# Value products of two attention tiles in every second slot, ahead of the transposes

**Trace summary.** The page is one execution under the profiler, slowest core; times in us unless marked ns, Lnnn a source line. Parts: engine busy times, 40 slices in busy tenths (PEclk is TensorE's granted clock), DMA queues, the critical chain, the costliest instruction groups (busy, mean ns, idle before and its releaser), DMA issues.

```text
span 1193.0 us, 20318 instructions; the slowest of 8 cores (1180.1 to 1193.0 us)
## 1 busy us (share of the span) xinstructions
PE 1036.2 (87%) x6352; PEld 478.6 (40%) x6352; DVE 683.2 (57%) x897; ACT 585.6 (49%) x1064; POOL 404.0 (34%) x431
## 2 busy tenths in 40 slices
PE   3687887989799888789999997996999988969996
PEld 1243333444344433344444443443444443434442
DVE  2276586849864465378696547655666573253301
ACT  3365545654554545346656554446665642263211
POOL 0034453133344465333333445550233453200003
PEclk9888999999999998899999999997999999979998
DMA  8913696877574848933755364461232413923431
GB/s 176 244 38 80 150 176 110 280 148 171 117 147 99 169 105 215 247 111 109 205 138 181 93 156 126 162 242 73 106 107 71 142 54 115 291 106 129 154 142 71
DMA packets 29864, 171.65 MB, mean 144 GB/s; under 512 B 4288, under 2 KB 4288, under 8 KB 16192
## 3 DMA queue, kind: packets, MB, share of 16 engines
q1 hardware_dynamic: 23184, 129.32, 32.3%
q0 software_dynamic: 6576, 41.03, 20.9%
HBM read 173.62 MB, written 37.75 MB: 177 GB/s over the span
## 4 chain that ended last, share of the span: by engine, by line
PE 59%; DVE 14%; DMA 11%; issue 8%; ACT 5%; POOL 1%; DVEq 1%; POOLq 0%; ACTq 0%; SPq 0%
PE pd L481 16%; PE pd L486 14%; PE pd L463 7%; DVE RR L722 5%; PE pt L417 4%; PE pd L452 3%; PE pd L471 3%; DMA WS<-w_down 3%; PE pd L476 3%; PE po L431 3%; PE pz L406 3%; DMA WS<-w_gb 3%; DMA WS<-w_in 2%; PE pd L455 2%; DMA ATB<-x 2%
## 5 line engine op out<-in xcount | busy, mean ns | idle before, releaser
L722 DVE TENSOR_TENSOR_SCAN RR<-pz,RR,MSK 128x512 f32<-128x512 f32 x192 | 235.6, 1269 | 107.8 <-ACT pz L538 103.6
L826 POOL TENSOR_TENSOR AA<-RR 128x1024 bf16<-128x1024 f32 (+3 forms) x160 | 265.9, 1662 | 8.6 <-DVE RR L722 2.4
L481 PE MATMUL pd<-H,WS 128*128 128x512 bf16 x1024 | 237.2, 388 | 9.9 <-ACT H L567 5.2
L486 PE MATMUL pd<-WS,ATB 128*128 128x512 bf16 x1024 | 235.8, 384 | 5.5 <-DMA WS<-w_down 5.5
L538 ACT ACTIVATE pz<-pz 128x512 f32<-128x512 f32 (+3 forms) x320 | 151.4, 514 | 130.8 <-PE pz L406 130.5
L481 PEld LDWEIGHTS pd<-H,WS 128*128 128x128 bf16 x1024 | 97.8, 99 | 131.4 <-issue 23.3
L545 ACT ACTIVATE AS<-pt 128x1024 bf16<-128x1024 bf16 (+3 forms) x160 | 143.9, 900 | 6.6 <-PE pt L417 6.5
L781 DVE TENSOR_TENSOR ATB<-pd,HB 128x512 bf16<-128x512 f32 x128 | 87.3, 688 | 103.0 <-ACT HB L603 98.1
L603 ACT ACTIVATE HB<-pd 128x512 f32<-128x512 f32 x128 | 76.4, 597 | 141.4 <-PE pd L481 127.3
L486 PEld LDWEIGHTS pd<-WS,ATB 128*128 128x128 bf16 x1024 | 96.0, 98 | 121.0 <-issue 11.6
L463 PE MATMUL pd<-HT,WS 128*128 128x512 bf16 x512 | 124.4, 397 | 17.8 <-DMA WS<-w_gb 13.1
(11 more groups left out here) (92 smaller groups left out, 954.4 us busy)
## 6 DMA issues: line engine op xcount, KB each, us to landing
WS<-wbf SPq DMA_DIRECT2D x54, 1024.0 KB, 6.0
wbf<-WS SPq DMA_DIRECT2D x22, 1024.0 KB, 8.7
WS<-wbf SPq DMA_DIRECT2D x20, 768.0 KB, 5.6
WS<-w_up POOLq DMA_DIRECT2D x12, 1024.0 KB, 10.4
WS<-w_down POOLq DMA_DIRECT2D x12, 1024.0 KB, 11.1
WS<-w_gb POOLq DMA_DIRECT2D x12, 768.0 KB, 10.5
X<-x SPq DMA_DIRECT2D x16, 512.0 KB, 9.4
out<-X SPq DMA_DIRECT2D x16, 512.0 KB, 8.4
```

The lines of the kernel that those rows point to most:

```text
L481: i = e.matmul(bank(u), wblk(u, 8 * (a % 4) + k), H2[:, k, :], start=k == 0, stop=k == 7)
L486: i = e.matmul(bank(u), AT[:, 8 * (j % 4) + f, a * 128:(a + 1) * 128], wblk(u, 4 * f, 512), start=j % 4 == 0 and f == 0, stop=j % 4 == 3 a ...
L722: e.tensor_tensor_scan(out=r[:, hd, c0 + 1:513], data0=PZ[(2 * n + hd) % 3][:, c0:512], data1=MSK[:, 0:512 - c0], initial=1.0 if t["diag"] ...
L826: e.tensor_tensor(out=AA[n % 3][:, :, c0:512], in0=r[:, :, c0:512], in1=r[:, :, c0 + 1:513], op=ALU.subtract).then_inc(su_d, 1)
```

**Timings so far.**

| | before |
|---|---|
| measured time, median of 3 runs | 1195.67 us (1194.49 to 1196.3) |
| profiled execution, span of the slowest core | 1193.0 us |
| mean granted TensorE clock, slowest core | 0.953 |
| busy: TensorE, VectorE, ScalarE, GpSimd | 87%, 57%, 49%, 34% |
| chain that ended last: TensorE, VectorE, DMA, issue | 59%, 14%, 11%, 8% |
| score products waiting for a scan (L406) | 36.5 us, 23 times |
| value products waiting for the eviction of their output (L431) | 4.0 us, 7 times |

**Task.**

```python
z = jnp.einsum('bhqd,bhkd->bhqk', qb, kb).astype(jnp.float32) * scale
mask = jnp.arange(t1)[None, :] < jnp.arange(t0, t1)[:, None]
log_1mb = jnp.where(mask, jax.nn.log_sigmoid(-z), 0.0)
tail = lax.cumsum(log_1mb, axis=3, reverse=True) - log_1mb
attn = jnp.where(mask, jnp.exp(jax.nn.log_sigmoid(z) + tail), 0.0)
outs.append(jnp.einsum('bhqk,bhkd->bhqd', attn.astype(vb.dtype), vb))
```

**Patch.** In every even slot n TensorE makes the value products of steps n-4 and n-3, right after the scores and ahead of the transposes; odd slots have no value products. AS has three buffers where it had two, and the waits follow.

```diff
-        AS_ = sb("AS", [128, 2048], BF16)
+        AS_ = sb("AS", [128, 3072], BF16)
...
-                m = n - 2
-                if 0 <= m < NST:
-                    t = STEPS[m]
-                    e.wait_ge(su_d, m + 1)
-                    if m:
-                        e.wait_ge(ev_d, m)
-                    for hd in range(2):
-                        for b in range(t["c0"] // 128, 4):
-                            i = e.transpose(PT3[:, hd, b * 128:b * 128 + 128], AA[m % 3][:, hd, b * 128:b * 128 + 128], IDN[:])
-                    i.then_inc(tr_d, 1)
-                m = n - 3
-                if 0 <= m < NST:
+                for m in (n - 4, n - 3) if n % 2 == 0 and 4 <= n < NST + 4 else ():
                     t = STEPS[m]
                     hp, q, c, b0 = t["hp"], t["q"], t["c"], t["c0"] // 128
-                    if m + 1 >= NST:
-                        e.wait_ge(ev_d, m + 1)
+                    e.wait_ge(ev_d, m + 1)
...
-                                         AS[m % 2][:, hd, b * 128:b * 128 + 128], start=t["first"] and b == b0,
+                                         AS[m % 3][:, hd, b * 128:b * 128 + 128], start=t["first"] and b == b0,
                                          stop=c == 0 and b == 3, skip_group_check=True)
                     i.then_inc(av_d, 1)
+                m = n - 2
+                if 0 <= m < NST:
+                    t = STEPS[m]
+                    e.wait_ge(su_d, m + 1)
+                    if n % 2:
+                        e.wait_ge(ev_d, m)
+                    for hd in range(2):
+                        for b in range(t["c0"] // 128, 4):
+                            i = e.transpose(PT3[:, hd, b * 128:b * 128 + 128], AA[m % 3][:, hd, b * 128:b * 128 + 128], IDN[:])
+                    i.then_inc(tr_d, 1)
...
-                    if m >= 2:
-                        e.wait_ge(av_d, m - 1)
-                    e.activation(AS[m % 2][:, :, c0:512], PT3[:, :, c0:512], AF.Copy).then_inc(ev_d, 1)
+                    if m >= 3:
+                        e.wait_ge(av_d, m - 2)
+                    e.activation(AS[m % 3][:, :, c0:512], PT3[:, :, c0:512], AF.Copy).then_inc(ev_d, 1)
```

More of the change, by code:

```diff
@@ L282, in build_nc @@
         AA = [AA_[:, i * 1024:(i + 1) * 1024].rearrange("p (h n) -> p h n", h=2) for i in range(3)]
-        AS = [AS_[:, i * 1024:(i + 1) * 1024].rearrange("p (h n) -> p h n", h=2) for i in range(2)]
+        AS = [AS_[:, i * 1024:(i + 1) * 1024].rearrange("p (h n) -> p h n", h=2) for i in range(3)]
         PT3 = PT[:].rearrange("p (h n) -> p h n", h=2)
```

**After the run.** New time over old: 0.9909, so faster.

The kernel with the change takes 1184.68 us against 1195.99 us before (medians of four runs each), a ratio of 0.9909 with a 95% interval of 0.989 to 0.9927: some 11 us faster. The prediction was 1183 us, between 1174 and 1194.

A forecast was written before the change was run, and what follows sets the result against it. TensorE was taken to bound the attention stretch (busy 87% of the span). Saving 24 us on shape changes and most of a 4.0 us output wait, with about 60% kept, some 13 us, gave 1183 us, range 1174 to 1194.

The forecast's parts named there:

- the fixed part of each group: TensorE's attention work per slot: about 0.1 us at each change between full array and halves, eight changes in a pair.
- Its other reading: TensorE, transposes into dense products: if that change still costs 0.1 us, only one change is saved, 8 us.
- the 4.0 us of value products waiting for the eviction of their output: TensorE's value products: the 4.0 us for which they waited on the output eviction should mostly go.
- the share that arrives: Time saved on TensorE: about 60% kept, since earlier savings only lengthen the wait where score products wait for scans.
- its 24 us: TensorE's attention work: five changes of shape in a pair instead of eight, 3 x 0.1 x 80 pairs = 24 us.
- some 13 us: Whole kernel: the gain expected to arrive after keeping about 60% of the savings.
- The named reason: Score products on TensorE: where the next waits 3.48 us for a VectorE scan, earlier savings only lengthen the wait.
- the other side: TensorE: more waits for VectorE, clock falling after each, later transposes delaying evictions; about 1202 us, slower given 0.09.
- a way to a slower kernel: Even slots: transposes later by some 0.6 us delay evictions; part of the about 1202 us case, slower given 0.09.

**Why the prediction was right, and which size in it was off.**

**The main cause.** The kernel is some 11 us faster because TensorE changes less often between the shapes in which it works: the full array (dense products, transposes), half of its rows (scores) and half of its columns (value products). Each change costs about 0.1 us, and a pair of slots has five of them instead of eight. The prediction read this from the fixed part of each group before the change, and the trace after shows it: transposes that run into dense products need 0.46 us for eight, where they needed 0.55 running into value products, and the attention work of a pair of slots takes 2.13 us instead of 2.44. That is 25 us of TensorE's time over 80 pairs; the prediction had 24. From scores to value products, one half to another, the change costs as much as from scores to the full array: scores take 0.32 us up to either. Its other reading, in which transpose to dense still costs 0.1 us and only 8 us are saved, is excluded by those rows.

With the value products of a single step, one step later than before, moved ahead of the transposes in every slot, without pairing and with the output evicted at the end of ScalarE's slot, the kernel was 10.9 us faster, and the whole change 9.6 us on the same chip (mean spans of dies whose four cores were each granted at least 0.945 of the clock, "even dies"). With the pairing kept but placed behind the transposes it was 8.5 us faster on even dies of another chip. So neither is needed for the gain: either way removes two shape changes a pair, and what the kernel gains comes from that and from the output wait that goes as well.

The Trainium skill, TensorEngine Tiling (Array Packing), "Key Properties", says that a change of tiling mode, not just of tile, drains TensorE. The trace agrees, with some 0.1 us at each change and none between transposes and dense products, which both use the full 128x128 array.

**The output eviction.** The forecast that the 4.0 us of value products waiting for the eviction of their output would go was right: the trace after has no such wait. With the order changed in every slot but the lag kept at three steps, it grew to 10.1 us instead, and only 5.5 us were gained on even dies. The wait is gone in all three kernels in which value products come a step later, so the added lag is the likely reason; it wasn't varied by itself.

**What arrives.** The step whose size was off is the share that arrives: the prediction kept about 60% of its 24 us, since score products would wait longer for VectorE's scans. Over the eight cores of the profiled executions the mean span fell from 1188.0 to 1176.9 us, 11.1 of 25 us, or 44%. The forecast's "some 13 us" isn't 60% of 24 either, which is 14.4. The slip brought it nearer to the measured gain, and that is luck. The named reason was right: score products wait for the scans 46.7 us on average instead of 36.8; the output wait of some 4 us went, other waits grew by as much, and all waits together are 9.9 us longer. With the scans cut to their last 128 columns in both kernels (they leave out the rest of the running product) the change made all waits no longer (111.4 and 110.7 us), and its gain was 19.2 us on even dies, where with whole scans it was about 10 on those of another chip. So some 10 us of TensorE's saving turns into waiting for VectorE; that part is shown.

A second part, which the prediction named only for the other side, came too: the mean granted clock of the eight cores fell from 0.953 to 0.950, by estimate about 3 us of the span (1180 x 0.0026, before rounding). The windows of the slowest core after the change show one stretch at the lower clock (us, busy us of TensorE and matmuls, granted clock, DMA share, GB/s):

```profile
704.00:709.00 5.00, 4.88 (x42) 1.00 0.01 2
716.70:718.70 2.00, 1.97 (x24) 0.50 0.89 359
718.70:720.70 2.00, 2.00 (x10) 0.50 0.66 279
720.70:722.70 2.00, 2.00 (x6) 0.50 0.00 0
724.40:728.40 4.00, 4.00 (x26) 1.00 0.67 144
```

TensorE waited 4.14 us for a scan up to 716.74 us and was then granted 0.50 of its clock, 1.2 GHz, through all three windows from 716.7 to 722.7 us, though busy; later it was back at 2.4 GHz. The Trainium skill, TensorE: Matmul & The Clock Gate, "What's actually happening", says that the gate is throttled by default and that activity releases it; these windows agree. But longer scan waits alone don't account for the lower mean clock. With the value products paired behind the transposes, score products waited 45.6 us for scans (mean of the six cores granted at least 0.945), nearly as long as with the whole change, and the mean clock on even dies was 0.9545 against 0.9529 for the kernel before, no lower; with the whole change, run again on the other chip, it was 0.9516 against 0.9538. What lowered it stays open. Of 25 us, then, 10 went into waits and by estimate 3 into the clock; 11.1 were measured, and about 1 stays unassigned.

**The transposes in even slots.** The prediction named as a way to a slower kernel that these transposes come later and delay evictions. They do come later, and ScalarE waits for them 15.8 us instead of 6.5. Yet the kernel didn't get slower by it: ScalarE is busy for 49% of the span before and 50% after, and has 5% of the chain both times.

**What to carry to other kernels.**

Read a group's true time on TensorE from its start to the next group's start, with two counts of the same group, and the fixed part shows; if it sits where the array changes its shape, order the groups so that work of the same shape stands side by side. Count what another engine lets through before more of it is removed: here the second step (pairing on top of the order) took another 10 us off TensorE's work and nothing off the time: all waits were 10 us longer, half of it for the scans, and the mean clock was 0.951 instead of 0.955. A reorder can move a product into an eviction it used to miss, so look at that wait beside the gain.

**What the runs showed that was not expected.**

The order without pairing, one step of lag more and the output evicted at the end of ScalarE's slot, is as fast as the whole change: 1174.6 against 1175.9 us on even dies of one chip, a difference within their scatter. Cutting the scans to 128 of up to 512 columns in the kernel before took only some 19 of the 37 us of scan waits away, with waits of up to 3.2 us left, so a scan's own length is only part of what a score product waits for.
